# Filler products in four more steps of a gated recurrence, and five in the last turn of the decode part

**Trace summary.** One profiled execution on the slowest core, in us unless ns is written; L12 is line 12 of the kernel. 1 busy time (PEld: TensorE's weight loads), 2 busy tenths in 40 slices (PEclk: granted clock), 3 DMA queues, 4 the chain that ended last, 5 costly groups with the idle time before them and its releaser, 6 DMA issues.

```text
span 975.5 us, 17049 instructions
## 1 busy us (share of the span) xinstructions
PE 909.1 (93%) x6836; PEld 759.0 (78%) x6836; DVE 349.2 (36%) x810; ACT 361.3 (37%) x748; POOL 334.7 (34%) x263
## 2 busy tenths in 40 slices
PE   2899999999988998887889999999999999999998
PEld 0545866777854454765679899999999999899997
DVE  2306414323657885742421262222222222300001
ACT  4115045431443876635242354333333333112120
POOL 0031230402549100341615653333444442425240
PEclk9799999997888999999999999999999999999999
DMA  9932443314095600583817422223232322342430
GB/s 310 348 150 87 166 137 106 115 29 177 2 265 138 159 1 1 180 247 99 249 45 218 128 66 87 87 87 88 87 88 87 87 87 82 73 126 83 131 83 24
DMA packets 129480, 117.29 MB, mean 120 GB/s; under 512 B 13923, under 2 KB 107812, under 8 KB 129172
## 3 DMA queue, kind: packets, MB, share of 16 engines
q1 hardware_dynamic: 124682, 100.64, 34.3%
q0 software_dynamic: 4720, 15.55, 5.2%
HBM read 110.88 MB, written 9.45 MB: 123 GB/s over the span
## 4 chain that ended last, share of the span: by engine, by line
PE 83%; DVE 5%; DMA 4%; ACT 3%; SPq 2%; issue 1%; POOL 1%; DVEq 0%; POOLq 0%
PE bank L1562 15%; PE bank L1563 15%; PE bank L1564 15%; PE bank L915 6%; PE bank L1026 3%; PE bank L1248 3%; PE bank L1008 3%; PE bank L994 3%; PE bank L1001 3%; DMA z<-in_w_ada_dram 2%; PE bank L1365 2%; PE bank L960 2%; PE bank L1335 1%; PE bank L1142 1%; POOL room_r L786 1%
## 5 line engine op out<-in xcount | busy, mean ns | idle before, releaser
L1563 PE MATMUL bank<-feat_r,ring_r 128*128 128x272 f32 x672 | 193.7, 288 | 0.0
L1562 PE MATMUL bank<-qk_r,ring_r 128*128 128x272 f32 x672 | 193.5, 288 | 0.0
L1564 PE MATMUL bank<-qk_r,ring_r 128*128 128x272 f32 x672 | 193.2, 288 | 0.0
L884 POOL TENSOR_TENSOR ring_r<-ring,ring_r 128x1024 fp32r<-128x1024 f32 x44 | 108.9, 2478 | 147.6 <-ACT ring_r L2003 147.6
L1564 PEld LDWEIGHTS bank<-qk_r,ring_r 128*128 128x128 f32 x672 | 126.5, 188 | 0.0
L1562 PEld LDWEIGHTS bank<-qk_r,ring_r 128*128 128x128 f32 x672 | 126.3, 188 | 0.0
L1563 PEld LDWEIGHTS bank<-feat_r,ring_r 128*128 128x128 f32 x672 | 126.0, 187 | 0.0
L2003 ACT ACTIVATE ring_r<-ring 128x1024 fp32r<-128x1024 f32 x44 | 46.2, 1053 | 91.6 <-DMA ring<-in_w_gate_dram 91.2
L861 POOL DMA_DIRECT2D z<-in_cache_kv_dram x64 | 34.2, 536 | 121.5 <-PE bank L915 82.4
L2604 DVE SCALAR_TENSOR_TENSOR z<-bank,conv,z 128x511 f32<-128x511 f32 x22 | 16.5, 750 | 134.1 <-ACT z L2030 134.1
L915 PE MATMUL bank<-cs,room 128*128 128x128 f32 (+3 forms) x300 | 43.7, 289 | 19.6 <-DMA room<-in_nsa_norm_dram 12.2
(11 more groups left out here) (472 smaller groups left out, 2038.1 us busy)
## 6 DMA issues: line engine op xcount, KB each, us to landing
ring<-in_w_ada_dram SPq DMA_DIRECT2D x8, 2048.0 KB, 9.6
ring<-in_w_up_dram SPq DMA_DIRECT2D x22, 512.0 KB, 3.8
ring<-in_w_gate_dram SPq DMA_DIRECT2D x22, 512.0 KB, 3.8
ring<-in_w_in_dram SPq DMA_DIRECT2D x3, 2048.0 KB, 9.0
room<-in_cache_kv_dram SPq DMA_DIRECT2D x32, 192.0 KB, 3.4
ring<-in_cache_kv_dram SPq DMA_DIRECT2D x27, 192.0 KB, 3.8
z<-in_w_ada_dram SPq DMA_DIRECT2D x2, 2048.0 KB, 20.5
z<-in_cache_kv_dram POOLq DMA_DIRECT2D x64, 64.0 KB, 4.5
```

What stands on the lines that cost most here:

```text
L884: pool.tensor_tensor(rounded(low), low, high_part(high), ALU.subtract).then_inc(u_split, 1)
L1562: pe.matmul(dst, rounded(high), rounded(x_high), start=first, stop=False)
L1563: pe.matmul(dst, rounded(high), rounded(x_low), start=False, stop=False)
L1564: return pe.matmul(dst, rounded(low), rounded(x_high), start=False, stop=last)
```

**Starting point.**

| | before |
|---|---|
| median of 3 runs | 981.81 us (979.71 to 982.06) |
| the profiled execution, its own time | 977.13 us |
| its span in the profile | 975.5 us |
| TensorE busy | 909.1 us, 93% |
| VectorE, ScalarE, GpSimd busy | 349.2, 361.3, 334.7 us |
| mean granted TensorE clock | 0.969 |
| share of the chain that ended last | TensorE 83%, VectorE 5%, DMA 4%, ScalarE 3% |

**Task.**

```python
def _gla(q, k, v, log_a, s0):          # gated linear attention, chunks of 16
    b = jnp.cumsum(la, axis=3)
    qe = q * jnp.exp(b); ke = k * jnp.exp(-b); kd = k * jnp.exp(b_last - b)
    att = jnp.where(causal, jnp.einsum('nbhid,nbhjd->nbhij', qe, ke), 0.0)
    o_intra = jnp.einsum('nbhij,nbhje->nbhie', att, v)
    def step(s, inp):
        qe_c, kd_c, v_c, dec_c = inp
        o = jnp.einsum('bhid,bhde->bhie', qe_c, s)
        s = dec_c[..., None] * s + jnp.einsum('bhjd,bhje->bhde', kd_c, v_c)
        return s, o
    ...

def _layer(x, c, p, gla_s0, conv_prev, nsa_fn):
    mod = silu(c) @ p['w_ada'] + p['b_ada']        # shift, scale, gate: 6 x 1024 columns
    z = (_rms(x, p['norm1']) * (1.0 + sc1) + sh1) @ p['w_in']
    o_g, s_new = _gla(...)                         # four heads
    o_c, o_s, o_w, ... = nsa_fn(...)               # compressed, selected and window attention
    x = x + g1 * (concat(o_g, o_n) @ p['w_out'])
    h2 = _rms(x, p['norm2']) * (1.0 + sc2) + sh2
    y = (gelu(causal_conv(h2 @ p['w_up'])) * (h2 @ p['w_gate'])) @ p['w_down']
    return x + g2 * y, ...
```

**Patch.** Steps two, three and four get three fillers each in bank 2 under the wait that step five had already: that the row of modulation group 6 has been copied out of bank 2. Step seven gets three, behind the wait that group 6 has been added from bank 2. In the last turn of the decode part five fillers follow the first two groups of transposes of x, ahead of the wait for VectorE's copy of the folded values.

```diff
                 if step == 0:
                     pe.wait_ge(mod_ok, 5)
                     keep_busy(2, 2)
-                if step == 5:
+                if step in (2, 3, 4, 5):
                     pe.wait_ge(ada_row, 7)
+                    keep_busy(2, 3)
+                if step == 7:
+                    pe.wait_ge(mod_ok, 7)
                     keep_busy(2, 3)
                 pe.wait_ge(att_ok, step + 1)
                 if step >= 1:
@@
                     pe.wait_ge(ld_x, 32)
                     x_flips(0)
                     x_flips(1)
+                    keep_busy(2, 5)
 
                 pe.wait_ge(da_dve, u * 12 + 9)
                 for s in range(SPT):
```

**Outcome.** The edit cost 1.1% of the run time.

The kernel became slower. Its median is 985.97 us (984.77 to 993.39, ten runs); the kernel before, run beside it, has 975.71 us (970.44 to 982.06, ten runs). The ratio is 1.0113, with a 95% interval of 1.0075 to 1.0152. That is 10.3 us between the medians. The time lies in the range of the prediction, but the change of it does not come near the 1.2 us that was forecast. The three runs that the forecast started from (981.81 us) stood 6 us above the median of ten.

A forecast was written before the change was run, and what follows sets the result against it. TensorE was taken to set the pace where the change acts. Fillers +4.5 us, clock -1.4 and -0.9, made +2.2 us; about one more off for falls behind step seven gave 983.0 us, range 977.5 to 987.0.

The forecast's parts named there:

- TensorE bounds the recurrence: From 195 to 235 us TensorE is busy all the time, so added work there lengthens the path.
- The price of a filler: One filler product was said to take 379 ns at full clock.
- the sum of the path: Three fillers in each of steps two, three, four and seven: 12 x 0.379 = 4.5 us, all on the path.
- the waits that come with the fillers would be free: Steps two to four and seven: the row is copied, and the modulation group added, early in the step.
- the five fillers of the decode part would cost next to nothing: Their 1.9 us fall almost wholly into a 1.76 us idle stretch where TensorE waits for VectorE.
- the credit for the clock: Clock won back: 1.4 us near 222 us, 0.9 us in decode, about one more behind step seven.
- a slow stretch near 222 us: Clock fall behind step four's fillers, expected to go for 1.4 us; the longer one after 225 us stays.
- the decode part: At 488 to 492 us the clock costs 1.7 us; about half was expected back, taken as 0.9 us.
- stretches that move: Clock falls behind step seven that move: about one us more taken off.
- Steps two and three run at full clock already and gain nothing: Steps two and three of the recurrence: clock already full, so no clock gain from their fillers.
- The start of the sum: The time of the kernel before that the forecast started from: 981.81 us, from three runs.
- the slowest rival that the prediction named: No clock fall goes away and shifted work meets one more slow stretch: 4.5 + 1.5 us, 987.8 us; chance of slower 0.33.

The follow-up runs named there:

- the twelve alone: The changed kernel without the five fillers of the decode part, keeping the twelve of the recurrence: 988.0 us, ratio 1.0134 to the kernel before.

**Why the prediction failed on the change, though the time lay in its range.**

The main cause of the 10.3 us by which the kernel became slower: twelve filler products of the recurrence lie on TensorE's path with nothing to fill, and they take 0.432 us each, 5.2 us in all. A kernel with all twelve in one row shows 5.18 us from the first of them to the instruction behind the last. Where the clock stays full, a group of three lengthens its step by 1.3 us (step two from 9.57 to 10.87 us). With the added waits alone, without their products, the kernel takes 975.1 us, as before (ratio 0.9998, 0.9960 to 1.0035), so it is the products and not the waits. This is half of the loss, and it is shown.

The other half goes with a lower clock. The whole change has 34.0 us of lost clock in the mean of its runs against 27.6 before (one less the granted clock, times the span), and over 58 runs of the kernel before each us of lost clock goes with 0.68 us of span: 6.4 x 0.68 = 4.4 us. With the 5.2 us that makes 9.5 of the 11.0 us between the mean spans. That lost clock and span go together in the means is measured; that the clock is the cause is argued, and what brings the lower clock is not settled. The two profiled executions warn against more: from the one before to the changed one the lost clock fell by 7.6 us (clock 0.969 to 0.977), so the same sum gives 5.2 - 5.2 = 0 us, and the span rose by 7.1. Of the 7.6 us, 5.4 lie in the first 45 us (the kernel before, then the changed kernel, up to the start of the same product; the clock is the number behind the five busy times):

```profile
0.00:44.93 44.93, 21.79 (x138) 12.77 (x139) 13.14 (x30) 13.19 (x20) 1.65 (x6) 0.88 0.98 340
...
0.00:44.31 44.31, 22.69 (x138) 12.94 (x139) 13.23 (x30) 13.19 (x20) 1.65 (x6) 1.00 0.97 345
```

TensorE is busy half of this time, and the full clock brought the next work forward by only 0.6 us. So what lost clock costs hangs on where it is lost, and 0.68 is a mean.

Point by point:

- That TensorE bounds the recurrence and that fillers there fill no wait was right. All four new groups are pieces of the chain that ended last.
- The price of a filler was put at 379 ns, the duration of a record. This is the term that was mis-sized in the sum of the path: a product is two records, which start 216 ns apart, so three products hold the engine for 1.29 us and twelve for 5.2 us, not 4.5.
- That the waits that come with the fillers would be free was right, as said above.
- That the five fillers of the decode part would cost next to nothing was right: alone they give 976.4 us (ratio 1.0013, 0.9981 to 1.0046). The forecast let them win 0.9 us. Fifteen transposes behind them take 1.86 us in both traces that have these fillers and 3.30 to 3.46 us in the eight that have not, a gain of about 1.5 us, too small for the times to show. In the changed kernel's trace the same transposes of the first turn took 3.39 us instead of 1.86 and cancelled it; they were slow too in two of the eight traces without decode fillers, so these fillers do not explain that.
- The step that failed is the credit for the clock. The forecast took off 1.4 us for a slow stretch near 222 us, 0.9 us for the decode part and one more for stretches that move, 3.3 us in all; in the means the clock was lower instead, which goes with 4.4 us more. The stretch near 222 us did go in the trace of the changed kernel (step five's group of three takes 1.56 us where it took 2.79), but the new fillers of step four can't take the credit. The group takes 1.56 us as well in all three kernels that change nothing ahead of it but waits: waits alone, decode fillers alone, and all twelve in step seven. Of the four traces with fillers in step four, three still have the slow step (2.09 us for the group with the twelve alone, 2.40 us with six in steps four and seven). That it was missing in the changed kernel is luck as far as the runs show. And a new slow stretch came up in step three, where the clock had been 1.00: eight products took 3.55 us instead of 2.09. From step two to step seven both kernels lose 6.8 us of clock (one less the clock, times the length of each step). "Steps two and three run at full clock already and gain nothing" was true as far as it went; that they could lose it was left out.
- The start of the sum was 6 us too high. Three runs gave a median of 981.8 us, ten gave 975.7, and over 58 runs, with clocks from 0.961 to 0.981, the kernel before is spread over 14 us. So it was luck that the time fell into the range: two errors offset each other, base too high by 6 us, change too low by 9 us. The measured change of 10.3 us is beyond even the slowest rival that the prediction named (4.5 + 1.5 us).

On the new stretch in steps three and four: it stood in at least one of the two in each of the five traces that have fillers in step two, those with only six fillers and with all twelve in step two among them, and in none of the five that have none there (before, waits alone, decode fillers alone, steps four and seven, all in step seven). That is one trace for each kernel, so it is a pattern and not a proof. It isn't the whole of the lower clock either: with all twelve in step seven, steps two to four are untouched, and the kernel is still 6.4 us slower at least. The kernels with six fillers lost 0.7 us more clock than the kernel before, in the mean of their 23 runs, which is within the error of 1.3; those with twelve lost 5.3 us more, in the mean of their 35 runs (error 1.2). Whether that is the longer delay ahead of all later work, and where in it the clock falls, no run here separates.

The Trainium skill, "TensorE: Matmul & The Clock Gate", section "What's actually happening", says that the gate has only two levels and that the same kernel meets a different number of slow matmuls from run to run, as it depends on the phase at its start. The trace agrees with the first: in the kernel before, the granted clock is 1.00 in each half microsecond from 221.0 to 222.0 us and 0.50 in each from 222.5 to 225.5 us. The runs fit the second, as the mean clock of the same kernel goes from 0.961 to 0.981 over them, but no run here shows the phase. The same page, section "Back-to-back issue gap", gives N / 2.4 + 2.5 ns as the isolated gap from one matmul to the next, 109 ns for 256 columns. The 432 ns measured for one filler are four times 108; that a filler passes four times is an estimate from this and no row shows it.

**What to carry to other kernels.**

A filler pays only where the engine would stand idle: price it by the time from its start to the start of what follows, not by the duration of its record, and on a path that is busy without a gap write its whole time down as cost. A stretch at full clock has nothing to win from a filler but can lose its clock, so a credit for a slow stretch that should vanish needs a debit for one that may appear. Before taking such a credit, profile the unchanged kernel again: the stretch near 222 us stood in its one trace and in none of three traces in which the work ahead of it was the same. Before reading a half per cent from a kernel whose clock falls from run to run, take ten or more runs of both sides and set their mean clocks beside their times.

**What the runs showed of the hardware that was not expected.**

The mean clock of one kernel differs between executions by up to 0.020 (0.961 to 0.981), and its span goes with it, from 966.9 to 981.3 us. In the recurrence the clock fell while TensorE had no idle time at all: it was 0.74 in the 13.10 us of step six of the kernel before, with 13.10 us busy. In the first 45 us a clock of 1.00 instead of 0.88 brought the work forward by only 0.6 us. More matmul work did not mean a higher clock. In the five traces with fillers in step two, the projection's products behind the narrow ones of step three or four ran slower than in the traces without (3.3 to 3.8 us for eight, against 2.1), though TensorE was busy without a gap ahead of them.
